# A transformer block with 32 experts on eight cores: bf16 copies of expert weights in 64-row pieces, one copy more, and another order of the input stage

## What was changed

- Each copy of an expert unit from `wx` to `wb` is issued as four transfers (32 partitions, seen as 64 rows of 2,048 elements) where it was one of 256 rows. The semaphore count that the expert loop waits for is four times as large.
- One unit more is copied (66): the sixth unit of expert 22. The points of issue change: one copy fewer with weight unit 2, one more with unit 9, one more at the router.
- Input stage: the gain row, spread over the partitions by four matmuls, is copied out of PSUM by VectorE, one piece of 512 behind each matmul (before: by ScalarE in two pieces behind all four). For tiles 0 to 3 the second half of each transposed tile is evicted by ScalarE (`hT_act`); `xnorm(4)` comes after the loop; ScalarE takes on one set of statistics fewer before the K loop; within the loop VectorE does `xnorm(m + 5)` before `K_out(m - 1)`.
- The third and fourth quarters of weight unit 0 are issued after tiles 4 and 5 of x have landed (before: tiles 3 and 4).

```diff
-CONV = [(ex, j) for ex in range(2, 32) for j in ((1, 3, 5) if ex == 31 or (ex >= 24 and ex % 2 == 0) else (1, 3))]
+CONV = [(ex, j) for ex in range(2, 32) for j in ((1, 3, 5) if ex == 31 or (ex >= 22 and ex % 2 == 0) else (1, 3))]
...
         copies = {
-            2: [(s_qk, 11), (s_qk, 13), (s_qk, 15)],
+            2: [(s_qk, 11), (s_qk, 14)],
...
-            9: [(s_u, 10)],
+            9: [(s_u, 9), (s_u, 12)],
...
-        router_copies = [(s_o, v) for v in (25, 26, 27, 28)]
+        router_copies = [(s_o, v) for v in (25, 26, 27, 28, 29)]
...
+        def hTd_count(i, half):
+            return i + 1 if i < 4 else 2 * i - 3 + half
...
+            def copy_unit(d):
+                ex, j = CONV[d]
+                for q in range(4):
+                    e.dma_start(out=wb_d[d][32 * q:32 * q + 32, :].rearrange("p (a n) -> (p a) n", a=2), in_=wx_d[ex, j][32 * q:32 * q + 32, :].rearrange("p (a n) -> (p a) n", a=2)).then_inc(s_cv, 16)
...
                     if u == 0:
-                        e.wait_ge(s_xs[(2, 3, 3, 4)[q]], 16)
+                        e.wait_ge(s_xs[(2, 3, 4, 0)[q]], (16, 16, 16, 32)[q])
...
-                    e.dma_start(out=wb_d[done].rearrange("p (a n) -> (p a) n", a=2), in_=wx_d[CONV[done][0], CONV[done][1]].rearrange("p (a n) -> (p a) n", a=2)).then_inc(s_cv, 16)
+                    copy_unit(done)
...
                 if ex == 2:
-                    e.wait_ge(s_cv, 16 * len(CONV))
+                    e.wait_ge(s_cv, 64 * len(CONV))
...
             def tr_x(i):
                 e.wait_ge(s_xn, i + 1)
                 for half in range(2):
-                    if i:
-                        e.wait_ge(s_hTd, 2 * i - 1 + half)
+                    if i and half and i <= 4:
+                        e.wait_ge(s_hTa, i)
+                    elif i:
+                        e.wait_ge(s_hTd, hTd_count(i - 1, half))
...
             for n in range(4):
-                t = e.matmul(ps[:, n, :], ones_f[0:1, :], g1r[:, n * 512:(n + 1) * 512], start=True, stop=True)
-            t.then_inc(s_g1p, 1)
+                e.matmul(ps[:, n, :], ones_f[0:1, :], g1r[:, n * 512:(n + 1) * 512], start=True, stop=True).then_inc(s_g1p, 1)
...
                 if n < 16 and hh == 0:
-                    e.wait_ge(s_hTd, 8 * tg + 8)
-                if n >= 4:
+                    e.wait_ge(s_hTd, hTd_count(4 * tg + 3, 0 if tg == 0 else 1))
+                    if tg == 0:
+                        e.wait_ge(s_hTa, 4)
+                if n < 4:
+                    e.wait_ge(s_g1c, n + 1)
+                else:
                     e.wait_ge(s_qkd, n - 3)
...
+            def hT_act(i):
+                e.wait_ge(s_tp1, 2 * i + 2)
+                e.activation(out=hTall(i)[:, 8:16, :], in_=ps[:, 7, :].bitcast(BF16).rearrange("p (k n) -> p k n", n=128), func=AF.Copy).then_inc(s_hTa, 1)
...
-            e.wait_ge(s_g1p, 1)
-            for n in range(2):
-                e.activation(out=g1B[:, n * 1024:(n + 1) * 1024], in_=psf(2 * n, 2), func=AF.Copy).then_inc(s_g1c, 1)
             stats(0)
             stats(1)
-            for i in range(4):
-                stats(i + 2)
+            stats(2)
+            hT_act(0)
+            stats(3)
+            hT_act(1)
+            hT_act(2)
+            hT_act(3)
+            stats(4)
             for m in range(32):
                 if m:
                     qk_square(m - 1, (m - 1) % 4)
-                if m < 10:
-                    stats(m + 6)
+                if m < 11:
+                    stats(m + 5)
...
-            e.wait_ge(s_g1c, 2)
+            for n in range(4):
+                e.wait_ge(s_g1p, n + 1)
+                e.tensor_copy(g1B[:, n * 512:(n + 1) * 512], ps[:, n, :]).then_inc(s_g1c, 1)
+            e.wait_ge(s_g1c, 4)
...
             def hT_dve(i):
-                for half in range(2):
+                for half in range(1 if i < 4 else 2):
...
             xnorm(0)
             for i in range(4):
-                xnorm(i + 1)
+                if i < 3:
+                    xnorm(i + 1)
                 hT_dve(i)
+            xnorm(4)
...
             for m in range(32):
                 if m < 12:
                     hT_dve(m + 4)
+                if m < 11:
+                    xnorm(m + 5)
                 if m:
                     K_out(m - 1)
-                if m < 11:
-                    xnorm(m + 5)
```

More of the change, by code:

```diff
@@ L237, in build @@
         s_rt1 = sem("p1_ln")
+        s_hTa = sem("hT_act")
         s_rc1 = sem("p1_rstd")
```

## What the kernel has to compute

```python
def reference(x, norm1_g, w_in, ..., w_expert_gate, w_expert_up, w_expert_down):
    B, S, D = x.shape                       # 4, 2048, 2048
    for l in range(DEPTH):                  # 1
        h = rms_norm(x, norm1_g[l])
        z = h @ w_in[l]
        u = jax.nn.gelu(z[..., OFF_U:OFF_V])
        v = jax.nn.gelu(z[..., OFF_V:OFF_Q])
        q = z[..., OFF_Q:OFF_K].reshape(B, S, FOX_HEADS, HEAD_DIM)
        k = z[..., OFF_K:OFF_VA].reshape(B, S, FOX_HEADS, HEAD_DIM)
        va = z[..., OFF_VA:OFF_F].reshape(B, S, FOX_HEADS, HEAD_DIM)
        f_logit = z[..., OFF_F:OFF_GATE] + b_forget[l]
        gates = jax.nn.sigmoid(z[..., OFF_GATE:] + b_gate[l])
        g_sgu, g_fox = gates[..., :D], gates[..., D:]
        y_sgu = chunked_sgu(u, v, ...) @ w_proj_sgu[l]
        y_fox = forgetting_attention(q, k, va, f_logit, ...) @ w_proj_fox[l]
        x = x + (g_sgu * y_sgu + g_fox * y_fox) @ w_out[l]
        h2 = rms_norm(x, norm2_g[l])
        # 4 groups x 8 experts, top 2 of the best group;
        # expert: (silu(h2 @ w_g) * (h2 @ w_u)) @ w_d, width 512
        x = x + hierarchical_moe(h2, ...)
    return x
```

## The kernel as it stood

| | |
|---|---|
| time, median of 3 runs | 2094.53 us (2093.16 to 2096.67) |
| the profiled execution's own time | 2093.19 us |
| its span in the trace, slowest core (5) | 2091.7 us (cores: 2083.0 to 2091.7) |
| PE busy | 1881.0 us (90%) |
| PEld busy | 1031.8 us (49%) |
| DVE busy | 878.3 us (42%) |
| ACT busy | 438.5 us (21%) |
| POOL busy | 267.6 us (13%) |
| granted TensorE clock, cores | 0.971 to 0.978 |
| chain that ended last | PE 55%, DMA 38%, issue 3%, DVE 2%, ACT 1%, POOL 1% |
| HBM read, written | 607.81 MB, 76.55 MB |

### Profiler output for the unedited kernel

The page is one execution under the profiler, slowest core; times in us unless marked ns, Lnnn a source line. Parts: engine busy times, 40 slices in busy tenths (PEclk is TensorE's granted clock), DMA queues, the critical chain, the costliest instruction groups (busy, mean ns, idle before and its releaser), DMA issues.

```text
span 2091.7 us, 32665 instructions; the slowest of 8 cores (2083.0 to 2091.7 us)
## 1 busy us (share of the span) xinstructions
PE 1881.0 (90%) x12854; PEld 1031.8 (49%) x12854; DVE 878.3 (42%) x1345; ACT 438.5 (21%) x690; POOL 267.6 (13%) x512
## 2 busy tenths in 40 slices
PE   5899999889999999999988888888888888898896
PEld 3444444664444444444675545545544544554552
DVE  4711212221443022031454555555565555556655
ACT  5643015882120111100321101101111101110110
POOL 0000011000121100100112121121121111111110
PEclk9999999999999999999999999999999999999998
DMA  9999999999899999999998999999999999999996
GB/s 262 202 118 127 122 128 130 124 112 131 109 134 140 135 139 141 137 218 167 135 134 148 202 209 204 197 208 207 197 209 207 199 203 210 198 211 221 218 215 221
DMA packets 70806, 362.35 MB, mean 173 GB/s; under 512 B 9569, under 2 KB 9825, under 8 KB 56033
## 3 DMA queue, kind: packets, MB, share of 16 engines
q0 software_dynamic: 64176, 324.17, 94.1%
q1 hardware_dynamic: 6482, 36.08, 5.2%
HBM read 607.81 MB, written 76.55 MB: 327 GB/s over the span
## 4 chain that ended last, share of the span: by engine, by line
PE 55%; DMA 38%; issue 3%; DVE 2%; ACT 1%; POOL 1%; DVEq 0%; POOLq 0%; ACTq 0%; SPq 0%
DMA arena<-wx 36%; PE ps L705 11%; PE ps L735 5%; PE ps L541 5%; PE ps L720 5%; PE ps L523 4%; PE ps L835 4%; PE ps L644 3%; PE ps L659 3%; PE ps L579 3%; PE ps L880 2%; PE ps L614 2%; PE ps L594 2%; PE ps L757 1%; PE ps L816 1%
## 5 line engine op out<-in xcount | busy, mean ns | idle before, releaser
L1325 DVE TENSOR_TENSOR arena<-arena,ps 128x1024 f32<-128x1024 f32 x256 | 312.1, 1221 | 212.8 <-PE ps L880 211.8
L835 PE MATMUL ps<-arena 128*128 128x512 bf16 x1024 | 274.5, 394 | 118.0 <-DMA arena<-wx 116.2
L880 PE MATMUL ps<-arena 128*128 128x512 bf16 x1024 | 275.8, 394 | 4.1 <-DVE arena L1325 2.6
L816 PE MATMUL ps<-arena 128*128 128x128 bf16 x4096 | 241.2, 220 | 4.3 <-DVE arena L1307 3.3
L816 PEld LDWEIGHTS ps<-arena 128*128 128x128 bf16 x4096 | 233.0, 98 | 5.0 <-issue 4.8
L835 PEld LDWEIGHTS ps<-arena 128*128 128x128 bf16 x1024 | 99.2, 100 | 261.2 <-issue 161.8
L454 POOL DMA_DIRECT2D arena<-wx x254 | 135.1, 541 | 710.0 <-PE ps L867 374.9
L705 PE MATMUL ps<-arena 128*128 128x512 bf16 x1024 | 222.0, 379 | 0.0
L880 PEld LDWEIGHTS ps<-arena 128*128 128x128 bf16 x1024 | 102.4, 101 | 138.3 <-issue 28.7
L705 PEld LDWEIGHTS ps<-arena 128*128 128x128 bf16 x1024 | 100.1, 98 | 120.1
L1321 DVE CAST arena<-ps 128x1024 bf16<-128x1024 f32 x64 | 78.4, 1225 | 157.4 <-PE ps L816 157.4
(11 more groups left out here) (188 smaller groups left out, 1824.6 us busy)
## 6 DMA issues: line engine op xcount, KB each, us to landing
arena<-wx POOLq DMA_DIRECT2D x254, 512.0 KB, 22.3
wb<-wx POOLq DMA_DIRECT2D x65, 1024.0 KB, 32.0
arena<-wb POOLq DMA_DIRECT2D x65, 1024.0 KB, 26.5
arena<-wd POOLq DMA_DIRECT2D x104, 512.0 KB, 19.5
arena<-xo SPq DMA_DIRECT2D x16, 1024.0 KB, 14.6
arena<-xp SPq DMA_DIRECT2D x8, 1024.0 KB, 13.5
out<-arena SPq DMA_DIRECT2D x8, 1024.0 KB, 6.0
arena<-g2B SPq DMA_DIRECT2D x1, 1024.0 KB, 32.1
```

What stands on the lines that cost most here:

```text
L816: t = e.matmul(psG[:, cc * 128:(cc + 1) * 128], h2[:, j, c_ * 128:(c_ + 1) * 128], Sm[:, j, :], start=(j == 0), stop=(j == 7))
L835: t = e.matmul(ps[:, bank, :], XeT[ex % 2][:, c_, :], w3[:, k, :], start=(c_ == 0), stop=(c_ == 15))
L880: t = e.matmul(ps[:, 2 * hf + nn, :], SgT[x % 8][:, j, :], Yb[x % 4][:, n * 512:(n + 1) * 512], start=(q == 0), stop=(q == 1))
L1325: e.tensor_tensor(out=x1[:, j, hf * 1024:(hf + 1) * 1024], in0=x1[:, j, hf * 1024:(hf + 1) * 1024], in1=psf(2 * hf, 2), op=ALU.add).then_i ...
```

## Expected

TensorE was taken as starved in the first 105 us, nearly always busy after, and weight loads as the limit from about 1120 us. Sum: 2094.5 - 6 (front) - 3 (expert 22) = 2085.5, predicted 2086 us, range 2077 to 2096.

## Measured

Change in run time: -0.43%.

| | before | after |
|---|---|---|
| time, median of 7 runs each, on one chip | 2094.53 us | 2085.71 us |
| ratio after / before, 95% interval | | 0.9957 [0.9944, 0.9969] |
| span of the slowest core in the trace | 2091.7 us (core 5) | 2083.0 us (core 3) |
| spans of the eight cores | 2083.0 to 2091.7 | 2078.6 to 2083.0 |
| POOL busy | 267.6 us | 362.7 us |

The account below looks back on a forecast made before the run.

Parts of the forecast that it names:

- three terms: Whole kernel: input front 6 us, expert 22's added copy 3 us, splitting copies 0, taken off 2094.5 us.
- The front gains 6 us: Input stage: first normalize some 3.6 us earlier, more waits off the path, later weight quarter against it; 6 us taken.
- What the front gains travels to the end: Between input and expert stages: TensorE is nearly always busy, so the front's gain, taken as 6 us, reaches the end.
- The 66th copy gives 3 us; it is made where TensorE is the limit: Expert 22: one more converted unit saves 3 us; making the extra copy was not charged, as TensorE is the limit there.
- Splitting the copies: 0: Copy issue: splitting costs GpSimd some 1.6 us of issue per copy, mostly in idle time, so 0.
- The costs that the forecast did look at: Split copies: GpSimd issue, some 1.6 us per copy; 64-row transfers perhaps draining more slowly than one of 256.
- The strongest way to the slower side: Expert start: 64-row transfers drain more slowly, five router copies delay weights of experts 0 to 2; 2101 us; slower 0.11.

## Review

### Why the time came out as predicted, and why two of its three terms were wrong

The forecast was 2086 us (2077 to 2096) and the kernel took 2085.71, against 2094.53 before. The direction and the size are right; the reasoning behind them is only in part.

**The main cause.** The kernel is 9 us faster because its new input stage starts the V projection 10.5 us earlier and its copies in smaller pieces shorten attention, while an added copy takes most of the lead back at the start of the experts. TensorE reaches the experts 14.7 us earlier, as a mean of the cores: 10.5 us by the new input stage and 5.8 us in attention by copies issued in four pieces, less 1.6 us that are lost in the gates and the output. Two experts later 10.4 us of it are gone: from the SiLU of expert 0 to that of expert 2 the kernel takes 54.8 us instead of 44.4. There an added copy of 8.7 us of DMA time stands ahead of expert 2's weights, and the mean DMA share in 1100 to 1120 us has gone from 0.68 to 1.04. Two kernels with the new input stage and whole copies, which reach the experts at the same time, show the copy's part: 45.0 us without it and 52.6 with it. The other 2.8 us of the loss weren't taken apart. At the end the mean span of the cores is 5.8 us shorter and that of the slowest 8.7.

**"The front gains 6 us": about right in time, and by a larger gain at its source.** The forecast had the first normalize start 3.6 us earlier and some waits fall away. It started 3.8 us earlier as a mean of the cores, the first K matmul came 5.4 us earlier, and the waits of transposes for the normalize fell from 12.0 to 4.0 us. With the input stage alone the V projection started at 166.8 us instead of 177.1. In time the input stage was worth 5 us alone by the ratio (0.9976 [0.9948, 1.0004], so 0 to 11; 7 by the medians), and 6 us when it was added to the kernel with split copies (from 0.9985 to 0.9956).

**"What the front gains travels to the end": true of most of it alone, and false of the whole change.** It was read from TensorE's busy share: no gaps, so a shift passes through. With the input stage alone 7.9 of the 10.3 us were still there at expert 2. But TensorE's lack of gaps rested on weights that were just in time. With input stage and split copies, and 65 copies at the old points of issue, TensorE was 17.7 us ahead at the gated unit and 8.4 at the gates, for it waited 7.1 us for one weight unit. In the full change the loss came at the experts, as said. The DMA row of the page before, at 9 in nearly all of the 40 slices, was the warning.

**"The 66th copy gives 3 us; it is made where TensorE is the limit": wrong.** What it gives was sized well: expert 22 took 27.9 instead of 31.6 us. What it costs was set to zero. The copy with its new points of issue, alone, made the kernel 0.27% slower (ratio 1.0027 [1.0017, 1.0037]), 5.7 us: 8.7 us of DMA time for each copy, against 3.5 us saved at each load from it. In the full change no worth shows either way (0.9956 [0.9940, 0.9972] without it, 0.9957 [0.9944, 0.9969] with it). A reason can be read from the waits: its new points of issue also take one copy out of the stretch before the gated unit's weights, where with three copies TensorE waited those 7.1 us.

**"Splitting the copies: 0": wrong.** Alone it gave 0.15% (ratio 0.9985 [0.9974, 0.9996]), 3 us, and within the full change 5 us (0.9981 without it, 0.9957 with it). Four transfers of 64 rows are moved in packets of 16,384 bytes and 2.23 us, where one of 256 rows had 32,768 bytes and 4.36 us. With the split alone attention fell from 116.5 to 109.1 us. Its gaps with no visible cause fell from 10.9 to 6.2 us; the long ones end 1.0 to 1.6 us after a packet of instructions has landed, so TensorE was out of instructions, whose fetches go over the same DMA engines. Another 3.0 us is TensorE's own busy time, since the clock stood at its lower level, 1.2 GHz, for 16.2 us of attention before and for 8.5 with the split. The costs that the forecast did look at were small: GpSimd is busy 95 us longer, and its share of the chain that ended last stays at 1%. The slowest core gained more than the mean of the eight (8.7 against 5.8 us). The split isn't shown to be the reason: with the split alone attention took 106.3 to 112.7 us on the eight cores (111.8 to 122.9 before), yet their spans still went from 2080.0 to 2096.0.

**The strongest way to the slower side** was that slow router copies delay the weights of experts 0 to 2, at 2101 us. The place was right and the mechanism not: with the split alone the time from the SiLU of expert 0 to that of expert 2 stayed at 45.3 us (44.4 before). One copy more did it.

**Why the total fits.** Taken one by one, from the split alone (0.9985) over split and input stage (0.9956) to the full change (0.9957), the steps are worth 3, 6 and 0 us. The forecast had 0, 6 and 3. The sum was right because a gain put at nothing stood in for a gain that didn't come, and that is luck.

What stays open: the parts don't simply add up (alone they make -0.24, -0.15 and +0.27%, together -0.43%). The input stage was worth 0.24% alone, 0.29% with the split and 0.46% with the added copy; the added copy cost 0.27% alone and 0.05% with the input stage. That each part moves the points at which the queue falls behind is a reading and wasn't tested by itself. That the copy's new points of issue pay for it was read from the waits of two kernels; the new points with 65 copies weren't run, nor were split and 66 copies without the input stage. The parts of the input stage (the gain by VectorE, the evictions by ScalarE, the order in the loop, the later weight quarters) weren't run one by one. And only the copies' packet size was changed, not that of the weight loads.

### What to carry to other kernels

Price a background transfer by the time it keeps the DMA engines, read from the packet records or from GB/s in its own stretch, and compare that with what it saves later; "TensorE is busy there" doesn't make it free when the DMA share is near 1. When a front stage gets shorter, look for the stretches in which the DMA share is below 1: here the gain passed through one with a share of 0.68 and was lost when an added copy had filled it. If an engine pauses with no visible cause while long HBM-to-HBM transfers run, try them in smaller pieces, as its instructions may be waiting behind a packet, and look at the granted clock behind each pause.

### What was not expected of the hardware

- The size of a DMA packet of an HBM-to-HBM cast differed with the number of rows in the transfer: 32,768 bytes and 4.36 us for 256 rows, 16,384 bytes and 2.23 us for 64 rows. The rate is nearly the same; only what has to wait behind one packet changes.
- Gaps with no visible cause cost TensorE about 11 us in the 117 us of attention, up to 5.1 us at a time. Those of over 1 us ended 1.0 to 1.6 us after an instruction packet had landed, which makes instruction fetch their cause.
- Around the end of a long gap the granted clock was at its lower level: 0.50 for 6.8 us at the gap of 5.02 us. Halving the copies' packets cut the time at this level in attention from 16.2 to 8.5 us.
- Moving one 1 MB copy by some 910 us to the front of the kernel, at the same total, cost about 14 us by the ratios (0.9957 to 1.0023 [0.9994, 1.0052]), and some 9 us by the medians.
